# The U jobs behind the third group's keys and values, whose rows return from DRAM, and query norms as row scalars

## The chip, the cores and the metric

The kernel runs on the 8 cores of one Trainium2 chip. Every core runs the same program on its own data and exchanges nothing with the others: cores 0 to 3 hold one half of the sequence and cores 4 to 7 the other, each of them one residue class modulo 4 of the tokens of its half and one of the 8 sample tokens. The metric is the device time of the slowest core in microseconds (us). Changes within 2% of it are treated as no change in the verdicts.

## The reference

```python
h = (rms_norm(x, norm_g) * (1.0 + scale) + shift)
proj = h @ w_in                       # 1024 -> 8192
q, k, v, z_a, u_b, z_b, g_a, g_b = jnp.split(proj, cuts, axis=-1)
q = rms_norm(q.reshape(heads), q_gain[:, None, :]) * (HEAD_DIM ** -0.5)
k = rms_norm(k.reshape(heads), k_gain[:, None, :])
# three head groups x 4 heads x 128, (window, dilation) = (128,1), (512,4), (2048,16)
...
s = jnp.where(valid, einsum(q, k_gathered), -jnp.inf)
...
a = combine_groups(outs, lses)        # the three groups weighted by their softmax denominators
p = pool_mix(u_b, ...)                # trailing means over 2, 4, 8, 16 positions minus the token, a 128x128 map per group
ya = (a * silu(z_a)) @ w_a_out
yb = (p * silu(z_b)) @ w_b_out
m = sigmoid(g_a) * ya + sigmoid(g_b) * yb
return x + gate * (m @ w_out)
```

The program also returns the key and value rows of the prompt (in `kv0`, `kv1`, `kv2`), and for the sample token the shifted state buffers with its own new rows. The combination weighted by the denominators equals one softmax over the keys of all three groups together, and the kernel computes it so.

## The kernel before, in words

All matrices are float32. A projection product is made in three passes over two parts of each operand (a part that is rounded for the fast format, called `wH`, `clsH`, `hH`, and the rest, `wL`, `clsL`, `hL`): `three_pass` issues L1230, L1231 and L1232 for each of 8 slices of the depth, so 24 matmuls a job, of 256 or 258 columns.

The work is a list of 128 **jobs**, made by `plan()`. A job is one product of 24 (at the end 12) matmuls into one of three banks of PSUM (job number modulo 3). The order is K and V of group 0 (jobs 0 to 35), K and V of group 1 (36 to 47), the four **U** jobs of the pooling branch (48 to 51), K and V of group 2 (52 to 59 and 60 to 67), twelve Q jobs, one for each head (68 to 79), four ZB (80 to 83), four ZA (84 to 87), sixteen GA and GB (88 to 103), and the outputs YA, YB, Y. Each of the engines walks the same list in its own program and does its part of job n, n-1, n-2 at its step n; nothing is reordered at run time. Where an engine waits, everything behind it on that engine waits.

- **TensorE**, at step n: the `small` products of the sample row (L1276) for the weights that are split at this step, the product of job n, for a key job two steps back its two transposes (L1341), and so on. A `small` product is followed by `select` (L1286 or L1290), which waits until ScalarE has copied the small result into `rows` (L687). Two small products at one step therefore go hand in hand with ScalarE, and the product of job n comes behind the first `select`.
- **ScalarE**, at step n: copies into `rows`, the high part of the weights (`wH`, L663), then the evacuation of job n from PSUM (V L715, U and gates L740; squares of K L707, of Q L721), then the transposed keys of job n-2 (L755), then the high part of the means (L760).
- **VectorE**: low parts of weights (`wL`, L890), key norms (`kst`, L930 and L938), the `means` of the pooling branch (L980 to L986) at the steps in `MEAN_AT`, the query norms, and in the attention the masking with a running maximum (L1020).
- **GpSimd**: `windows`, the trailing sums that the means need, for the slices k in `POOL_WINDOWS`; afterwards the low parts of the weights of Q, ZB, ZA, YA, YB and Y (L616).
- **SyncE** issues every DMA in one order: at step n the weights whose slot became free with job n (L400; it first waits until the product of job n is done), gate matrices (L438), kept rows of job n-3 (`outputs`, L451 and L460), pieces of the state copy (L478), each of which waits for the product of job n-1.

The pooling branch turns `hH` and `hL` in place into the means: `hL[k]` and `hH[k]` are the inputs of the U jobs. The same memory is later `K2T`, `V2` (keys and values of group 2), `QT`, `mask`, and the two parts of the attention's scores. So before, U comes ahead of group 2, and the first U job needs all eight means.

The attention runs in eight steps (head h, half b of the rows), spread over the 16 jobs ZA to GA5/GB5 (**hooks**). An even hook has, behind its product, the values of the step before and the scores of this step (L1386 to L1391); the odd hook has its product and then the transposes of the exponentials (L1404). In between lie the masking and maximum on VectorE (L1020, L1023) and the exponential on ScalarE (L780).

Query norm before: squares (L721), a matmul with a matrix of ones that gives every row the sum (L1352), square root (L698), reciprocal (L944), and three multiplications into `QT` (L952, L954), for each of the 12 heads.

## Time and profile before

| | |
|---|---|
| runs, median (lowest to highest) | 529.11 us (528.33 to 538.99), 3 runs |
| the profiled execution | 525.73 us |
| its span on the slowest core (core 2) | 523.9 us; all cores 515.6 to 523.9 |
| granted TensorE clock, mean of core 2 | 0.961 of full speed |
| busy: TensorE matmul, VectorE, ScalarE, GpSimd | 461.9, 286.9, 220.4, 164.4 us |
| DMA | 82.93 MB in all, queue busy 50.6% of 16 engines' span |

The profile is of one execution, on its slowest core, and all windows below are us from the start of that span. TensorE has 88% of the span, so a stretch in which it is not busy, or has less than the full clock, is where time can be won or lost.

### The profile page before, as it was taken

How to read it: one execution, taken by the hardware profiler on the slowest of the kernel's cores; microseconds unless marked ns; L12 is line 12 of the kernel's file. 1: busy time of each engine (PE TensorE's matmuls, PEld its weight loads, DVE VectorE, ACT ScalarE, POOL GpSimd, SP SyncE). 2: the span in 40 equal slices, each digit the busy share in tenths (PEclk: the TensorE clock that was granted, in tenths of full speed). 3: DMA queues.
4: the chain of work that ended last, by engine and by line, in shares of the span. 5: the costliest groups of instructions: out<-in, count | busy, mean ns of one | idle time of the engine just before them, and what ended most of it. 6: DMA issues, size and time to landing. Idle time of an engine off the chain costs nothing.

```text
span 523.9 us, 9352 instructions; the slowest of 8 cores (515.6 to 523.9 us)
## 1 busy us (share of the span) xinstructions
PE 461.9 (88%) x3791; PEld 416.5 (80%) x3791; DVE 286.9 (55%) x481; ACT 220.4 (42%) x456; POOL 164.4 (31%) x134
## 2 busy tenths in 40 slices
PE   0648899998999798299999999799999999999797
PEld 0226898998789687298888988689888888899797
DVE  0574877755413999953330037476456565648821
ACT  2234655644421463224443244345654434653330
POOL 0000000190695997000003255557100000077770
PEclk9959899999899989879999999899999999999989
DMA  7999701135312523235944578995543452456431
GB/s 194 323 326 262 248 15 41 28 85 186 107 62 80 182 63 81 91 105 188 296 130 148 168 217 225 274 282 160 205 156 104 138 205 108 145 159 226 155 113 50
DMA packets 28634, 82.93 MB, mean 158 GB/s; under 512 B 4192, under 2 KB 13208, under 8 KB 26304
## 3 DMA queue, kind: packets, MB, share of 16 engines
q1 hardware_dynamic: 28592, 82.34, 50.6%
q8 instruction: 30, 0.49, 0.4%
q14 instruction: 12, 0.10, 0.1%
HBM read 76.49 MB, written 15.82 MB: 176 GB/s over the span
## 4 chain that ended last, share of the span: by engine, by line
PE 61%; DMA 15%; DVE 11%; ACT 4%; issue 4%; SPq 3%; DVEq 0%; ACTq 0%
PE ps L1230 17%; PE ps L1232 16%; PE ps L1231 16%; DMA x_raw<-in_xc 5%; DMA ada_in<-in_ada 4%; DVE means_raw L980 4%; DMA out_kv<-kst 2%; PE ps L1423 2%; DMA gate_in<-in_gada 2%; ACT wH L663 2%; DVE xsq L1117 2%; PE ps L1276 2%; PE ps L1386 2%; ACT xsq L635 1%; PE ps L1404 1%
## 5 line engine op out<-in xcount | busy, mean ns | idle before, releaser
L616 POOL TENSOR_TENSOR wL<-w_raw,wH 128x1024 fp32r<-128x1024 f32 x36 | 87.2, 2436 | 216.2 <-ACT wH L663 216.2
L663 ACT ACTIVATE wH<-w_raw 128x1024 fp32r<-128x1024 f32 (+1 forms) x68 | 80.9, 1203 | 28.3 <-DMA w_raw<-in_ws 28.3
L1230 PE MATMUL ps<-clsH,wH 128*128 128x258 f32 x288 | 86.0, 299 | 1.4 <-DVE QT L954 1.3
L1230 PE MATMUL ps<-wH,hH 128*128 128x256 f32 x288 | 85.2, 296 | 1.1 <-DVE hL L866 1.1
L890 DVE TENSOR_TENSOR wL<-w_raw,wH 128x1024 fp32r<-128x1024 f32 (+1 forms) x32 | 53.9, 1688 | 54.0 <-ACT wH L663 54.0
L1232 PE MATMUL ps<-wL,hH 128*128 128x256 f32 x288 | 82.8, 287 | 0.0
L1231 PE MATMUL ps<-wH,hL 128*128 128x256 f32 x288 | 82.8, 287 | 0.0
L1232 PE MATMUL ps<-clsL,wH 128*128 128x258 f32 x288 | 82.0, 285 | 0.0
L1231 PE MATMUL ps<-clsH,wL 128*128 128x258 f32 x288 | 81.9, 284 | 0.0
L1230 PE MATMUL ps<-wH,clsH 128*128 128x256 f32 x224 | 66.3, 296 | 0.0
L1231 PE MATMUL ps<-wH,clsL 128*128 128x256 f32 x224 | 64.4, 288 | 0.0
L1232 PE MATMUL ps<-wL,clsH 128*128 128x256 f32 x224 | 64.2, 287 | 0.0
L1230 PEld LDWEIGHTS ps<-wH,hH 128*128 128x128 f32 x288 | 56.4, 196 | 4.8 <-issue 4.5
L1230 PEld LDWEIGHTS ps<-clsH,wH 128*128 128x128 f32 x288 | 54.9, 191 | 6.2 <-issue 5.7
L1231 PEld LDWEIGHTS ps<-wH,hL 128*128 128x128 f32 x288 | 56.0, 195 | 0.3
L1232 PEld LDWEIGHTS ps<-wL,hH 128*128 128x128 f32 x288 | 56.2, 195 | 0.0
L1231 PEld LDWEIGHTS ps<-clsH,wL 128*128 128x128 f32 x288 | 55.0, 191 | 0.3
L1232 PEld LDWEIGHTS ps<-clsL,wH 128*128 128x128 f32 x288 | 55.0, 191 | 0.0
L1230 PEld LDWEIGHTS ps<-wH,clsH 128*128 128x128 f32 x224 | 43.8, 196 | 3.3 <-issue 3.3
L944 DVE RECIPROCAL rsq<-rsq 128x258 f32<-128x258 f32 x12 | 21.2, 1766 | 41.9 <-ACT rsq L698 41.9
L1232 PEld LDWEIGHTS ps<-wL,clsH 128*128 128x128 f32 x224 | 43.8, 196 | 0.0
L1231 PEld LDWEIGHTS ps<-wH,clsL 128*128 128x128 f32 x224 | 43.7, 195 | 0.0
(227 smaller groups left out, 883.8 us busy)
## 6 DMA issues: line engine op xcount, KB each, us to landing
w_raw<-in_ws SPq DMA_DIRECT2D x56, 512.0 KB, 4.2
w_raw<-in_ws SPq DMA_DIRECT2D x12, 1024.0 KB, 6.9
ada_in<-in_ada SPq DMA_DIRECT2D x8, 1024.0 KB, 15.4
out_skv<-in_state SPq DMA_DIRECT2D x39, 172.0 KB, 4.4
x_raw<-in_xc SPq DMA_DIRECT2D x3, 1536.0 KB, 21.3
gate_in<-in_gada SPq DMA_DIRECT2D x8, 512.0 KB, 10.1
out_skv<-in_state SPq DMA_DIRECT2D x24, 168.0 KB, 4.3
out_kv<-kst SPq DMA_DIRECT2D x14, 128.0 KB, 5.5
```

What stands on the lines that cost most here:

```text
L616: nc.gpsimd.tensor_tensor(slot_of(wL, n), slot_of(w_raw, n), f32(slot_of(wH, n)), ALU.subtract).then_inc(w_lo_pool, 1)
L663: nc.scalar.activation(slot_of(wH, n), slot_of(w_raw, n), ACT.Copy).then_inc(w_hi, 1)
L890: nc.vector.tensor_tensor(slot_of(wL, n), slot_of(w_raw, n), f32(slot_of(wH, n)), ALU.subtract).then_inc(w_lo, 1)
L944: nc.vector.reciprocal(rsq[:, i % 2, :], rsq[:, i % 2, :]).then_inc(q_rs, 1)
L980: done = nc.vector.scalar_tensor_tensor(means_raw[:, k, w * CW:w * CW + OWN], sums[w][:, 3:WIN], 1.0 / POOLS[w], at[:, 3:WIN, 3], ALU.mult ...
L1117: nc.vector.tensor_tensor(m32[f % 2], tA[f % 2], tB[f % 2], ALU.add).then_inc(m_sum, 1)
L1230: nc.tensor.matmul(out, sH, mvH, start=(i == 0), stop=False)
L1231: nc.tensor.matmul(out, sL, mvH, start=False, stop=False)
L1232: last = nc.tensor.matmul(out, sH, mvL, start=False, stop=(i == len(terms) - 1))
L1276: last = nc.tensor.matmul(out, ts[:, k, :], weights(w_raw, n, k), start=(k < 4), stop=(k >= 4))
L1386: nc.tensor.matmul(bank(3), q(0), k0[:, 0:512], start=True, stop=True)
L1423: nc.tensor.matmul(out, PT[:, a, :], v, start=(a == 0), stop=False)
```

## The change

The jobs of group 2's keys and values move ahead of U, so U becomes jobs 64 to 67, and K and V of group 2 become 48 to 55 and 56 to 63. The memory of `K2T` and `V2` is then still in use for the means. So ScalarE writes the transposed keys and the value rows of group 2 into one of three new buffers (`stage`, one for each third of the 16 jobs). SyncE stores the keys' buffer to a DRAM tensor `k2_dram`; the value rows go only to the output `kv2`, one DMA in place of five. At job Q0+6 (74), when all of it has landed, two DMAs of 1 MB bring `K2T` and `V2` back from DRAM, and the first scores wait for them (`g2_in`). The steps of `MEAN_AT` are spread from 36 to 56 (before 36 to 43), GpSimd makes the windows of slices 3 to 7 (before 3, 4 and 6), and VectorE all low parts of the means. The gate matrices' loads move from jobs 53, 72, 76 to 69, 73, 77, their products from 71, 75, 79 to 72, 76, 79.

The queries: `QT` gets query times gain only. The sum of squares is a matmul with the squares as weights and one column of ones, which gives one number for each row; at the end of the 12 heads one square root and one reciprocal make `rq`, with the sample's own sums in a last matmul. In the attention, `mask_max` scales the scores of each group by that group's column of `rq`, so it is three instructions over 640, 256 and 128 columns.

```diff
     keys_values(1)
+    keys_values(2)
     blocks("U", 4)
-    keys_values(2)
     blocks("Q", GROUPS * HEADS)
...
-        MEAN_AT = [V0_LAST + 1 + i for i in (0, 1, 1, 3, 5, 6, 7, 7)]
+        MEAN_AT = [V0_LAST + 1 + i for i in (0, 1, 1, 4, 8, 12, 16, 20)]
-        POOL_WINDOWS = PRE_ORDER + (3, 4, 6)
-        POOL_LOWS = (3, 4)
+        POOL_WINDOWS = PRE_ORDER + (3, 4, 5, 6, 7)
+        POOL_LOWS = ()
...
-        GATE_LOAD = {first_of("U") + 5: range(GATE_BUFS), Q0 + 4: range(GATE_BUFS, 2 * GATE_BUFS), Q0 + 8: range(2 * GATE_BUFS, KT)}
-        GATE_RUN = {Q0 + 3: range(GATE_BUFS), Q0 + 7: range(GATE_BUFS, 2 * GATE_BUFS), Q0 + 11: range(2 * GATE_BUFS, KT)}
+        GATE_LOAD = {Q0 + 1: range(GATE_BUFS), Q0 + 5: range(GATE_BUFS, 2 * GATE_BUFS), Q0 + 9: range(2 * GATE_BUFS, KT)}
+        GATE_RUN = {Q0 + 4: range(GATE_BUFS), Q0 + 8: range(GATE_BUFS, 2 * GATE_BUFS), Q0 + 11: range(2 * GATE_BUFS, KT)}
...
+                        if g == 2:
+                            sp.wait_ge(kT_evac, KJ[n] + 1)
+                            sp.dma_start(k2_dram[G2J[n]], staged_rows(n)).then_inc(staged[G2J[n] % STAGES], 16)
...
-                            for j in range(CLASSES):
-                                sp.dma_start(V2[QUAD * tile:QUAD * (tile + 1), j, cols], v2_rows(n)[j::CLASSES, :]).then_inc(moved, 16)
+                            sp.dma_start(dst[:, 1, cols], staged_rows(n)).then_inc(staged[G2J[n] % STAGES], 16)
...
+                    if n == Q0 + 6:
+                        for i in range(STAGES):
+                            sp.wait_ge(staged[i], stage_moves(i, len(G2J)))
+                        sp.dma_start(K2T[:, :, :], k2_dram.rearrange("i p x -> p i x")).then_inc(g2_in, 16)
+                        sp.dma_start(V2[:, :, :], rows_of).then_inc(g2_in, 16)
...
+                        if j["g"] == 2:
+                            act.wait_ge(staged[G2J[n] % STAGES], stage_moves(G2J[n], G2J[n]))
                         nc.scalar.activation(dst, bank(n % 3)[:, 0:2 * E], ACT.Copy).then_inc(act_freed, 1)
...
-                    nc.vector.tensor_tensor_reduce(sm[:, s % 2, :], all_scores, mask[:, step_of(s)[1], :], 1.0, -3e38, ALU.subtract, ALU.max,
-                                                   mx[:, s % 2:s % 2 + 1]).then_inc(s_masked, 1)
+                    for g, (a, b) in enumerate(((0, KEYS0), (KEYS0, KEYS0 + 2 * P), (KEYS0 + 2 * P, KEYS))):
+                        done = nc.vector.tensor_tensor_reduce(sm[:, s % 2, a:b], all_scores[:, a:b], mask[:, step_of(s)[1], a:b], rq[:, GROUPS * s + g:GROUPS * s + g + 1],
+                                                              -3e38, ALU.subtract, ALU.max, mx[:, s % 2, g:g + 1])
...
+                    for b in range(2):
+                        at = GROUPS * (2 * h + b) + g
+                        last = nc.tensor.matmul(bank(7)[:, at:at + 1], sq[:, i % 2, b * P:(b + 1) * P], ones[:, 0:1], start=True, stop=True)
```

The order on the engines, at three places. First ScalarE around the first value jobs of group 2. Before, the values (L715) have no small products near them, only weights:

```order
L755 ACTIVATE K2T<-ps 128x8x32
L715 ACTIVATE sza<-ps 128x256
L755 ACTIVATE K2T<-ps 128x8x32
L715 ACTIVATE sza<-ps 128x256
L755 ACTIVATE K2T<-ps 128x8x32
L663 ACTIVATE wH<-w_raw 128x1024 x2
L715 ACTIVATE sza<-ps 128x256 x4
```

The same place in the changed kernel, from the evacuation of K53 (the third last key job); L719 are the value rows, L762 the transposed keys, L698 the copies into `rows`, L767 the last high part of the means:

```order
L762 ACTIVATE stage<-ps 128x256
L719 ACTIVATE stage<-ps 128x256
L762 ACTIVATE stage<-ps 128x256
L719 ACTIVATE stage<-ps 128x256
L762 ACTIVATE stage<-ps 128x256
L698 ACTIVATE rows<-ps 128x128 x2
L674 ACTIVATE wH<-w_raw 128x1024 x2
L719 ACTIVATE stage<-ps 128x256
L767 ACTIVATE hL<-means_raw 128x1032
L719 ACTIVATE stage<-ps 128x256 x3
L698 ACTIVATE rows<-ps 128x128 x2
```

The U weights' small products and their two copies into `rows` now stand behind the second value job (57) and again behind the sixth (61), and each write to `stage` waits for the DMA of the third last one.

Second, SyncE's issues in the Q jobs. Before, from the value rows of job 67 to the weights issued at job 75 (gate matrices at job 72):

```order
L460 DMA out_kv<-sza 128x256
L462 DMA V<-sza 32x256 x4
L478 DMA out_skv<-in_state 16x2752
L400 DMA w_raw<-in_ws 128x1024 x2
L438 DMA gate_in<-in_gada 128x1024 x3
L413 DMA out_pool_p<-gates 15x512
L413 DMA out_spool<-gates 1x512
L478 DMA out_skv<-in_state 16x2688
L400 DMA w_raw<-in_ws 128x1024
L478 DMA out_skv<-in_state 16x2752
L400 DMA w_raw<-in_ws 128x1024 x2
```

And in the changed kernel, from job 71 to 74 (gate matrices at job 73; `k_dram` is `k2_dram`):

```order
L406 DMA w_raw<-in_ws 128x1024 x2
L419 DMA out_pool_p<-gates 15x512
L419 DMA out_spool<-gates 1x512
L484 DMA out_skv<-in_state 16x2688
L406 DMA w_raw<-in_ws 128x1024
L444 DMA gate_in<-in_gada 128x1024 x3
L484 DMA out_skv<-in_state 16x2752
L406 DMA w_raw<-in_ws 128x1024
L513 DMA K2T<-k_dram 128x8x256
```

All eight gate matrices, the mask and the 2 MB that come back are now issued within jobs 68 to 77; before, three gate matrices and the mask were issued at jobs 52 and 53.

Third, VectorE in an attention step. Before:

```order
L1020 ISA sm,tiny<-ps,mask 128x1024
L1020 ISA tiny 128x1
L1023 TENSOR_SCALAR tiny<-tiny 128x1
L890 TENSOR_TENSOR wL<-w_raw,wH 128x1024
L1028 COPY PT<-ps 128x512
```

In the changed kernel:

```order
L1037 ISA sm,tiny<-ps,mask,rq 128x640
L1037 ISA tiny 128x1
L1037 ISA sm,tiny<-ps,mask,rq 128x256
L1037 ISA tiny 128x1
L1037 ISA sm,tiny<-ps,mask,rq 128x128
L1037 ISA tiny 128x1
L1041 TENSOR_REDUCE tiny<-tiny 128x1
L897 TENSOR_TENSOR wL<-w_raw,wH 128x1024
```

One pass over 1024 columns became three passes, and the maximum of three numbers stands where one number was negated.

## Rows read from the trace of the kernel before

**Rows 1.** The page, part 2: TensorE's granted clock in 40 equal slices.

```profile
PEclk9959899999899989879999999899999999999989
```

**Rows 2.** Busy us and counts (x) by stretch, granted clock, DMA share, GB/s.

```profile
core 2: us, PE busy (x) PEld busy (x) DVE busy (x) ACT busy (x) POOL busy (x), PEclk, DMA share, GB/s
150.00:160.00 10.00, 10.00 (x87) 10.00 (x87) 0.15 (x1) 1.16 (x3) 9.25 (x13) 1.00 0.16 46
166.00:243.00 77.00, 61.46 (x525) 54.68 (x523) 64.22 (x89) 30.38 (x68) 39.47 (x29) 0.91 0.37 116
...
220.00:230.00 10.00, 7.07 (x48) 6.26 (x49) 9.31 (x11) 4.06 (x7) 0.00 (x0) 0.58 0.01 2
...
302.00:351.00 49.00, 44.49 (x355) 38.78 (x354) 28.26 (x45) 19.85 (x36) 27.37 (x12) 0.97 0.90 250
245.00:265.00 20.00, 20.00 (x169) 17.98 (x168) 6.80 (x12) 9.44 (x32) 0.00 (x0) 1.00 0.95 302
```

**Rows 3.** TensorE's waits in 166 to 243 us: total, times, longest.

```profile
PE ps L1290 <- ACT rows L687: 10.6, 2, 9.5
PE ps L1341 <- DVE kst L938: 4.9, 3, 3.4
```

**Rows 4.** ScalarE in order of time, 221 to 223 us: start, length, wait ahead.

```profile
221.38 1.06 ACT L760 ACTIVATE hL<-means_raw 128x1032 fp32r<-128x1032 f32 x1 [5.91 <-DVE means_raw L982]
...
222.61 0.27 ACT L687 ACTIVATE rows<-ps 128x128 f32<-128x128 f32 x1
```

**Rows 5.** TensorE's longest wait in 302 to 351 us.

```profile
PE ps L1263 <- DMA gate_in<-in_gada: 3.1, 3, 1.5
```

**Rows 6.** GpSimd's three windows: their first row and their last.

```profile
166.31 2.87 POOL L603 TENSOR_TENSOR x_raw<-hH,hL 128x1036 f32<-128x1036 f32 x1 [5.91 <-PE ps L1232]
...
201.87 0.20 POOL L612 TENSOR_TENSOR means_raw<-means_raw,const 128x4 f32<-128x4 f32 x1
```

**Rows 7.** DMA issues of SyncE, 275 to 283 us: start, length.

```profile
275.13 0.82 SPq L400 DMA_DIRECT2D w_raw<-in_ws  x2
...
277.51 0.58 SPq L451 DMA_DIRECT2D out_kv<-kst  x1
```

**Rows 8.** The kept key and value rows: us from issue to landing.

```profile
DMA to landing us min/median/max: 1.9/4.3/7.2
```

**Rows 9.** Waits in 243 to 302 us.

```profile
ACT sza L715 <- DMA V<-sza: 10.4, 3, 5.9
...
PE ps L1341 <- DVE kst L938: 1.4, 2, 1.1
```

**Rows 10.** DMA issues in 240 to 370 us: count, KB each, median us to landing.

```profile
w_raw<-in_ws SPq DMA_DIRECT2D x23, 512.0 KB, 5.2
gate_in<-in_gada SPq DMA_DIRECT2D x8, 512.0 KB, 10.1
out_skv<-in_state SPq DMA_DIRECT2D x14, 172.0 KB, 5.2
...
mask<-in_mask SPq DMA_DIRECT2D x1, 1024.0 KB, 9.7
```

**Rows 11.** The query sums, and matmuls of one column.

```profile
L1352 PE MATMUL ps<-sq,ones x24: 378/379/797, 305.4 to 354.7; 128*128 128x258 f32 x24
...
L1452 PE MATMUL ps<-ones,kc x8: 169/250/250, 460.3 to 461.0; 128*128 128x1 f32 x8
```

**Rows 12.** The second of eight attention steps, one scores-to-transposes turn.

```profile
381.58 1.23 DVE L1020 CUSTOM_DVE_ANT_0 sm<-ps,mask 128x1024 f32<-128x1024 f32 x1 [1.64 <-PE ps L1391]
...
383.03 1.15 ACT L780 ACTIVATE sm<-sm,tiny 128x1024 f32<-128x1024 f32 x1 [3.78 <-DVE tiny L1023]
...
384.09 0.18 ACT L780 ACTIVATION_READ_ACCUMULATOR sm<-sm,tiny 128x1 f32 x1
...
384.33 0.25 PEld L1404 LDWEIGHTS ps<-const,sm 128*128 128x128 f32 x2
```

**Rows 13.** VectorE on 128 columns out of PSUM; ns min/median/max.

```profile
L1038 DVE TENSOR_SCALAR o_sb<-ps,tiny x8: 350/351/351, 379.6 to 459.3; 128x128 f32<-128x128 f32 x8
```

More of the change, by code:

```diff
@@ L209, in build @@
         rows = sb("rows", [P, 2 * E])
+        stage = sb("stage", [P, 3, 2 * E])
         kss, krs = (sb(n, [P, 3, 2]) for n in ("kss", "krs"))
-        rsq = sb("rsq", [P, 2, CW])
+        rq = sb("rq", [P, 3 * GROUPS * HEADS])
+        qs = sb("qs", [P, 3, GROUPS * HEADS])
         tiny = sb("tiny", [P, 64])
@@ L221, in build @@
         tA, tB, m32 = ([mix_tmp[:, (2 * i + n) * CW:(2 * i + n + 1) * CW] for n in range(2)] for i in range(2 + 1))
-        mx, nm, psum_row, rinv = (tiny[:, 2 * i:2 * i + 2] for i in range(4))
+        nm, psum_row, rinv = (tiny[:, 2 * i:2 * i + 2] for i in range(1, 4))
+        mx = tiny[:, 58:64].rearrange("p (s g) -> p s g", g=GROUPS)
         sc, pT = tiny[:, 8:20], tiny[:, 20:32]
@@ L232, in build @@
         q_dram = nc.dram_tensor("q_dram", [GROUPS * HEADS, E], F32, kind="Internal").ap()
+        k2_dram = nc.dram_tensor("k2_dram", [2 * CLASSES, P, 2 * P], F32, kind="Internal").ap()
         new_dram = nc.dram_tensor("new_dram", [12, 2 * E], F32, kind="Internal").ap()
@@ L262, in build @@
             "sT_done s_neg s_exp p_ready pback_done p_read vw_ready as_done as_ready").split())
-        V2_BUFS = 4
+        STAGES = 3
         stored, copied = sem("stored"), sem("copied")
-        v2_moved = [sem(f"v2_moved{i}") for i in range(V2_BUFS)]
+        staged = [sem(f"staged{i}") for i in range(STAGES)]
+        g2_in, pstate_in = sem("g2_in"), sem("pstate_in")
         dve_step, pool_step = sem("dve_step"), sem("pool_step")
@@ L272, in build @@
         KJ, QJ = in_order("K"), in_order("Q")
-        V2J = {n: i for i, n in enumerate(n for n in jobs_of("V") if JOBS[n]["g"] == 2)}
-        v2_rows = lambda n: sza[:, V2J[n] % V2_BUFS, 0:2 * E]
+        G2J = {n: i for i, n in enumerate(n for n in jobs_of("K", "V") if JOBS[n]["g"] == 2)}
+        staged_rows = lambda n: stage[:, G2J[n] % STAGES, :]
+        stage_moves = lambda i, before: 16 * sum(j % STAGES == i % STAGES for j in range(before))
         SMALLS = [n for n, u in enumerate(UNITS) if u["row"] is not None or u["kind"] == "U"]
@@ L562, in _ @@
                 sp.wait_ge(copied, 16 * (len(pieces) + 1))
-                for i in range(V2_BUFS):
-                    sp.wait_ge(v2_moved[i], 16 * (1 + CLASSES) * len(V2J) // V2_BUFS)
                 for i in range(3):
@@ L726, in _ @@
                         func = {"U": ACT.Copy, "ZB": ACT.Silu, "ZA": ACT.Silu}.get(kind) or (ACT.Copy if hook_at[n] < RAW_HOOKS else ACT.Sigmoid)
-                        if kind == "ZA" and f == 0:
-                            for i in range(V2_BUFS):
-                                act.wait_ge(v2_moved[i], 16 * (1 + CLASSES) * len(V2J) // V2_BUFS)
                         if kind == "U" and f == 0:
@@ L1390, in scores @@
                         at = b * P + QUAD * j
-                        last = nc.tensor.matmul(bank(4)[QUAD * j:QUAD * (j + 1), 512 - P:], QT[:, 2 * HEADS + h, at:at + QUAD], K2T[:, h, j, :], start=True, stop=True)
+                        keys = K2T[:, h // 2 * CLASSES:(h // 2 + 1) * CLASSES, h % 2 * P + QUAD * j:h % 2 * P + QUAD * (j + 1)]
+                        out = bank(4)[QUAD * j:QUAD * (j + 1), 512 - P:].rearrange("p (t m) -> p t m", m=QUAD)
+                        last = nc.tensor.matmul(out, QT[:, 2 * HEADS + h, at:at + QUAD], keys, start=True, stop=True)
                     last.then_inc(s_done, 1)
@@ L1415, in values @@
                         pe.wait_ge(act_freed, freed_count[max(j["n"] for j in JOBS if j["kind"] == "V")])
-                        for i in range(V2_BUFS):
-                            pe.wait_ge(v2_moved[i], 16 * (1 + CLASSES) * len(V2J) // V2_BUFS)
+                        pe.wait_ge(g2_in, 32)
                     if s:
```

108 lines of the change are left out of this document (60 added, 48 removed).

## The prediction

> **What bounds the kernel now.** I read the granted clock of the page first: of 40 slices it is low in the fourth, and otherwise clearly only around the eighteenth [rows 1]. Each slice is 13.1 us, so that is 220 to 235 us. Then the table by stretches [rows 2]. A stretch with nothing in the way (150 to 160 us) has 87 matmuls in 10 us, 0.115 us each. From 166 us, where the last job of group 0 is done, to 243 us, where the last U job is, there are 525; at that rate they are 60.3 us of the 77. About a quarter of them are small ones that take about half that time, so the true loss is some 17 to 20 us. The waits name it: TensorE waited 9.5 us for one copy into `rows`, and 3.4 us for one key norm [rows 3]. ScalarE's order of time says why the copy was late: it stood behind the high part of the last mean, which had waited 5.91 us for VectorE when it began at 221.38 us [rows 4]. Then the clock: 220 to 230 us has 7.07 us of busy TensorE but 48 matmuls, where 61 would fit, at a granted clock of 0.58, between the levels of 2.4 and 1.2 GHz. So the wait costs another 13 x 0.115 = 1.5 us behind itself.
>
> The other loose stretch is the Q jobs: 302 to 351 us, 355 matmuls, which at 0.115 us are 40.8 us [rows 2]. TensorE's named waits there are 3.1 us for gate matrices [rows 5]; the DMA share is 0.90.
>
> **The change part by part.**
>
> **1. U later (a gain).** The means need not be ready at job 48 any more but at job 64, some 50 us later. GpSimd took from 166.31 to 202.07 us for three windows [rows 6], so 12 us each, and five take 60 us, to 226 us. The steps of `MEAN_AT` ask for them at jobs 40, 44, 48, 52, 56: the last two at about 228 and 240 us, behind the windows. What goes is the 9.5 us, its clock loss, the second copy's 1.1 us and the shorter key waits. What stays is the 3.4 us with its own clock loss of under 1 us: it comes of means 0 to 2, which stand at the same steps. From 17 to 20 us less 4 are 13 to 16; I take -14.5.
>
> **2. Staging through three buffers (a new wait).** What is late next is ScalarE, in the value jobs. Buffer i is written again three jobs later. Value row 56 needs the buffer of key 53, whose transposed copy is only made at ScalarE's step 55. In the trace the same place of group 2 is at 275 to 286 us (its jobs have numbers higher by 4). SyncE is held until product 55 is done, then issues 1 MB of weights from 275.13 us, and its next rows with a state piece among them until 277.51 us [rows 7]. The changed kernel has stores of `k2_dram` among them, and the one in question is issued at about 277.5 too. Ahead of it in the queue lie 1.05 + 5 x 0.13 MB or so, at about 300 GB/s 5.5 us; I put its landing at 282.5, when value 56 had been done for 4.3 us. From there it is a loop: value 56 copied, key 54 copied (0.38 us each), its DMA issued (0.1), landed, value 57 copied, key 55 copied, and only then the first copy into `rows` of the U weights. With an uncongested landing of 2.6 us the copy starts at 286.8, and the small product that it belongs to is done at 283.3: TensorE waits 3.8 us with the product of job 58 behind it, the same pair of lines as the 9.5 us of today. At job 62 a like pair waits for values 59 to 61, each behind the DMA of the job three before, with SyncE held at job 59 until its product is done: 1.4 us. With 1 us for the clock that is +6. Landing times of such rows are 1.9 to 7.2 us [rows 8]. With 1.9 the first wait is 1.1 us and the second goes, +1; with 7.2 the loop is one DMA longer by 4.6 and the second wait comes too, +10. Before, ScalarE waited 10.4 us for these buffers as well, but TensorE only 1.4 us in the stage [rows 9], because no small product stood there.
>
 The trace has 1.9 at the least and 4.3 in the middle, so it agrees only where the queue is idle.
>
> **3. The Q jobs' DMA (about nothing, from both sides).** From product 68 to the last two gate matrices, ahead of the matmuls behind product 79, the queue must move 10 weights of 0.524 MB, 8 gate matrices of as much, the 1.05 MB mask, 0.26 MB for the pooling map, 2.10 MB of `K2T` and `V2`, some 7 pieces of state at 0.176: 14.0 MB [rows 10]. That it moves in order is seen in the landing of a gate matrix, 10.1 us for what takes 1.7 alone [rows 10]. The same piece of time before is 302 to 351 us: 250 GB/s at a share of 0.90, so 278 GB/s if it were full; 245 to 265 us had 302 at 0.95, or 318 [rows 2]. So 14.0 MB take 44 to 50.5 us; in the middle 47.3, with 1.5 us for the landing and 1 for the matmuls 49.8. Before it was some 48.5. The matmuls alone would need 41, so what VectorE and SyncE gain here (12 long reciprocals, 32 issues fewer) is hidden behind the queue: TensorE stands before gate matrices 6 and 7, behind the 2.1 MB, for some 6 us. I take +2 with the clock. The lower end is 46.5 us, -2, and another -2 if the clock stays up; the upper is 53, +4.5, and 1.5 for the clock: -4 to +6.
>
> **4. Query sums.** A product of 258 columns, two passes of 0.38 us that overlap by nearly half, becomes two products of one column, four passes. Eight such passes of L1452 start between 460.3 and 461.0 us [rows 11], 0.1 us each, so 0.4 stands against some 0.45: nothing.
>
> **5. The masking (a loss).** In an attention step the exponential's last row ends at 384.09 + 0.18 = 384.27, and the transposes begin at 384.33 [rows 12]: TensorE has 0.06 us to spare, and ScalarE and VectorE are the ones that set the turn. One pass of 1024 columns takes 1.23 us, one of 128 takes 0.35 [rows 12, 13]: 0.97 ns a column and 0.22 us at rest. Three passes of 640, 256 and 128 are 1.66 us. So +0.43 less 0.06, eight times: +3.0 us. If such passes overlap by half of the rest it is +1; if the scale from memory costs a further 0.25 us each step it is +5. Nothing speaks for a gain.
>
> The Trainium skill, "VectorE: DVE Perf Modes", section on the TRN2 errata, warns that many small tiles pay the latency each time; it puts 120 cycles on a source in PSUM, 0.125 us at 0.96 GHz, by which the step would grow by 0.25 and the part cost 1.5 us. The rows here have 0.22, and they decide.
>
> **Sum.** -14.5 + 6 + 2 + 3 = -3.5 us: 522.2 for an execution like the profiled one (525.73), and since that one lies 3.4 below the median of 529.11, 525.6 as a median; I say 525.5. A measurement of this kernel tells little under 2%, 10.6 us, from no change.
>
> **The rivals.**
>
> **A. Both new waits stay hidden.** For it: every one of them is a queue that I rebuilt from landing times, and the rows of group 2 had four buffers and 32 more issues before without holding TensorE. Against: the hand in hand of ScalarE and TensorE is in the program's order. Then -14.5 + 1 - 4 + 2 = -15.5: 513.6.
>
> **B. The queue gets slower, and the kernel with it (slower).** One mechanism: gate matrices 6 and 7 stand behind 2.1 MB, on all eight cores at once. It decides from the rate: at 250 GB/s, the mean of today's stretch, the 14.0 MB take 56, and with landing and matmuls 58.5, +10, and with a wait of 15 us the clock falls as at 220 us, +2. The sum is -14.5 + 6 + 12 + 3 = +6.5: 535.6. With the staging as I take it, it is slower than before below some 270 GB/s. For it: 278 is what the full queue had; against: 318 in the other full stretch.
>
> **C. U's means still hold.** Five windows on GpSimd run beside VectorE longer, and each of `MEAN_AT` waits in VectorE's order for a window with key norms behind it. If windows take 14 us instead of 12, mean 4 and 5 come late and hold keys of group 2: 5 us of the gain are lost, 530.6. Against: 12 us were measured beside a busier VectorE.
>
> **How the numbers follow.** The forecast has 0.45, A 0.30, B 0.18, C 0.07. The forecast's own range is 516 to 534. A reaches from 510 to 518, and two thirds of it lie above 512; B from 531 to 541. So 512 to 537 leaves 0.10 of A and 0.06 of B out. Faster by over 2%, under 518.5: nine tenths of A and a sixth of the forecast, 0.34. Slower by over 2%, above 539.7: a third of B, 0.06. Within: 0.60.
>
> **What the profile would show.** (1) No wait for `rows` over 2 us between 190 and 225 us, U's products at about 285 to 300 us. (2) A wait for `rows` (now L698) of 2 to 6 us at job 58, with ScalarE's `stage` behind DMA. (3) A DMA share near 1.0 from job 68 to 80 and one long wait for `gate_in` at its end. (5) A wait of 0.3 to 0.5 us ahead of the transposes in each of the eight steps, behind three masking rows. I am wrong if the queue moves over 330 GB/s there, if the stage buffers land in under 2 us, or if the clock falls in the Q jobs for long.

## The result, and the profile after

The changed kernel is **slower**: 536.85 us in the median (535.24 to 537.53, 4 runs) against 528.72 us before (526.59 to 538.99, 4 runs) on the same chip. The ratio is 1.0178, with a 95% interval of 1.0138 to 1.0219. Whether that is more than 2%, the interval leaves open. In some executions of any kernel here the cores of one die have a lower granted clock and take some per cent longer; the ratios leave these out and the medians do not. I had said 525.5, so the size is 11 us off and the sign is wrong; the time lies just inside the range, and rival B, which I gave 0.18, comes nearest.

The page after is that of core 4, the slowest. A slice is 13.4 us. What is new in the clock's row [rows 1] are the low slices 20, 21 and 23 (254 to 281 and 294 to 307 us) and 27 (348 to 361 us); the low place of before, at its slices 17 and 18, is gone.

```profile
span 534.7 us, 9373 instructions; the slowest of 8 cores (524.8 to 534.7 us)
PE 465.7 (87%) x3817; PEld 422.0 (79%) x3817; DVE 257.5 (48%) x477; ACT 218.8 (41%) x447; POOL 176.4 (33%) x150
PEclk9969899999899899999789899969999999999989
```

To see where the time went I cut the execution at four places that all kernels have: GpSimd's first window on `x_raw` (the end of job 35), the first query sum (behind product 69), the first product of the pooling map (behind product 81), the first scores. One core says too little, since cores of one execution differ by 2 to 4 us in a stage; so the table has the median of the eight cores in each kernel's profiled execution. Over all the kernels below, a stage of the same code still moved: by up to 3 us in the first two stages, by 1 us in the query jobs and by 0.5 us in the attention.

| stage | before | after | difference | my terms |
|---|---|---|---|---|
| up to the end of job 35 | 163.3 | 162.7 | -0.6 | 0 |
| jobs 36 to 69 | 139.4 | 137.9 | -1.5 | -14.5 + 6 = -8.5 |
| query jobs | 50.8 | 60.0 | +9.2 | +2 |
| to the first scores | 10.6 | 10.5 | -0.1 | 0 |
| attention and the rest | 155.4 | 157.8 | +2.4 | +3 |

So the attention is about as forecast, the query jobs are 7 us worse, and jobs 36 to 69 are 7 us worse.

One thing in the table isn't a cost. The sample row's part of the pooling, 16 products of one column, takes 1.9 us of TensorE (258.6 to 260.5 us in core 2 before). It comes four jobs behind the last U job, so with U later it moved from jobs 36 to 69 into the query jobs. Half of its lines, before and after, in core 2:

```profile
L1359 PE MATMUL ps<-const,gates x8: 245/245/266, 258.6 to 260.1; 15*128 15x1 f32 x8
```

```profile
L1385 PE MATMUL ps<-const,gates x8: 245/245/266, 306.5 to 307.9; 15*128 15x1 f32 x8
```

**Jobs 36 to 69.** TensorE's waits in that stretch of core 4 answer to [rows 3] and [rows 9]: the 9.5 us for `rows` is gone from its old place, but two waits of about 3 us for the same pair of lines have come at jobs 58 and 62, and a third at job 66, named "issue".

```profile
PE ps L1361 <- DVE kst L945: 8.1, 4, 4.6
PE ps L1310 <- ACT rows L698: 6.1, 2, 3.2
PE ps L1250 <- issue: 2.8, 1, 2.8
```

ScalarE's waits in the same stretch show what they come from: it stood 30.5 us before `stage` buffers, the longest 11.0 us. The 2.8 us "issue" belongs there too: product 66 waits for the copy of value 63, which waited 10.96 us for the DMA of value 60.

```profile
ACT stage L719 <- DMA out_kv<-stage: 21.2, 3, 11.0
...
ACT stage L719 <- DMA k_dram<-stage: 9.3, 2, 6.9
```

Only a part of such a wait is the transfer. SyncE stores the rows of job n-3 at its step n, behind the weights of that step, and for the weights it waits until product n is done. Value 60 was copied by 275.3 us (the first row is values 59 and 60). Its store was issued at 285.91, behind the weights of 285.05, and value 63, which needs the same buffer, was copied at 293.04:

```profile
274.59 0.72 ACT L719 ACTIVATE stage<-ps 128x256 f32<-128x256 f32 x2 [9.95 <-DMA out_kv<-stage]
...
285.05 0.82 SPq L406 DMA_DIRECT2D w_raw<-in_ws  x2
285.91 0.43 SPq L468 DMA_DIRECT2D out_kv<-stage  x1
...
293.04 0.39 ACT L719 ACTIVATE stage<-ps 128x256 f32<-128x256 f32 x1 [10.96 <-DMA out_kv<-stage]
```

Behind each of the three, the table by stretches (columns as in [rows 2]) shows the clock below full speed; the fourth row is the query jobs, the fifth what follows their longest wait.

```profile
255.00:262.00 7.00, 5.40 (x37) 4.95 (x38) 2.36 (x2) 3.00 (x6) 0.00 (x0) 0.57 0.35 87
275.00:282.00 7.00, 5.74 (x45) 5.01 (x45) 2.36 (x2) 3.34 (x7) 0.00 (x0) 0.76 0.08 30
292.00:298.00 6.00, 4.48 (x25) 4.51 (x26) 0.00 (x0) 2.83 (x5) 3.00 (x2) 0.72 0.68 235
302.00:355.00 53.00, 43.96 (x384) 41.20 (x383) 7.61 (x28) 17.71 (x28) 27.21 (x13) 0.97 0.97 292
356.00:362.00 6.00, 5.81 (x36) 4.54 (x29) 1.13 (x5) 0.42 (x1) 2.57 (x2) 0.51 0.18 74
```

**The query jobs.** The waits after 307 us, where [rows 5] had 3.1 us in three, the longest 1.5:

```profile
PE ps L1283 <- DMA gate_in<-in_gada: 9.6, 4, 8.3
```

Before, TensorE also waited in these jobs for VectorE's query norms (`QT`), which [rows 5] leave out: 2.4 us in the median of the eight cores, the longest wait 1.8 us. The changed kernel has no such wait. Core 4 before:

```profile
PE ps L1230 <- DVE QT L954: 2.4, 2, 1.8
```

The reader sees the cause in SyncE's order of time: the keys' and the values' read back are issued at 329 us, the last two gate matrices at 344.10 us behind them, and TensorE gets gate matrix 6 only at 355.37 us. The landings in the list of DMA issues (us, last column) are 12.9 and 19.1 us for the two megabytes.

```profile
329.20 0.43 SPq L513 DMA_DIRECT2D K2T<-k_dram  x1
329.67 4.02 SPq L515 DMA_DIRECT2D V<-out_kv  x1
...
344.10 1.84 SPq L444 DMA_DIRECT2D gate_in<-in_gada  x2
```

```profile
K2T<-k_dram SPq DMA_DIRECT2D x1, 1024.0 KB, 12.9
V<-out_kv SPq DMA_DIRECT2D x1, 1024.0 KB, 19.1
```

**The attention.** The second step's turn, which answers to [rows 12]. The passes begin 0.80 and 0.41 us apart, so each seam overlaps by some 0.08 us; from the first pass to the exponential it is 1.79 us, where it was 1.45. The transposes' weight load now has a wait, 0.28 us.

```profile
390.52 0.88 DVE L1037 CUSTOM_DVE_ANT_0 sm<-ps,mask,rq 128x640 f32<-128x640 f32 x1 [1.65 <-PE ps L1422]
...
391.32 0.48 DVE L1037 CUSTOM_DVE_ANT_0 sm<-ps,mask,rq 128x256 f32<-128x256 f32 x1
...
391.73 0.35 DVE L1037 CUSTOM_DVE_ANT_0 sm<-ps,mask,rq 128x128 f32<-128x128 f32 x1
...
392.12 0.16 DVE L1041 TENSOR_REDUCE tiny<-tiny 128x1 f32<-128x3 f32 x1
392.31 1.15 ACT L787 ACTIVATE sm<-sm,tiny 128x1024 f32<-128x1024 f32 x1 [4.12 <-DVE tiny L1041]
393.37 0.19 ACT L787 ACTIVATION_READ_ACCUMULATOR sm<-sm,tiny 128x1 f32 x1
...
393.60 0.53 PEld L1435 LDWEIGHTS ps<-const,sm 128*128 128x128 f32 x5 [0.28 <-ACT sm L787]
```

### The profile page after: what moved, and what is told of

Read it like the earlier page. It is cut to its first block, busy times and chain, and to the rows that moved or that the text cites. A ratio compares the mean times of both kernels' runs of the same rounds, so it can differ in the third digit from the quotient of the medians.

```text
span 534.7 us, 9373 instructions; the slowest of 8 cores (524.8 to 534.7 us)
## 1 busy us (share of the span) xinstructions
PE 465.7 (87%) x3817; PEld 422.0 (79%) x3817; DVE 257.5 (48%) x477; ACT 218.8 (41%) x447; POOL 176.4 (33%) x150
## 3 DMA queue, kind: packets, MB, share of 16 engines
q1 hardware_dynamic: 29776, 84.44, 49.9%
## 4 chain that ended last, share of the span: by engine, by line
PE 58%; DMA 18%; DVE 11%; ACT 5%; issue 4%; SPq 3%; DVEq 0%; ACTq 0%
PE ps L1250 15%; PE ps L1252 14%; PE ps L1251 14%; DMA x_raw<-in_xc 5%; DMA gate_in<-in_gada 4%; DMA ada_in<-in_ada 4%; DVE means_raw L996 3%; PE ps L1453 2%; DVE sm L1037 2%; ACT sm L787 2%; PE ps L1435 2%; DVE xsq L1135 2%; PE ps L1415 2%; PE ps L1296 1%; ACT xsq L646 1%
## 5 line engine op out<-in xcount | busy, mean ns | idle before, releaser
L1250 PE MATMUL ps<-wH,clsH 128*128 128x256 f32 x224 | 67.4, 301 | 0.0
L600 POOL CAST clsH<-hH 128x256 fp32r<-128x256 f32 x8 | 5.1, 642 | 101.2 <-DVE hL L859 101.2
## 6 DMA issues: line engine op xcount, KB each, us to landing
ada_in<-in_ada SPq DMA_DIRECT2D x8, 1024.0 KB, 15.5
out_kv<-kst SPq DMA_DIRECT2D x14, 128.0 KB, 4.9
```

The source lines that it names most:

```text
L1250: nc.tensor.matmul(out, sH, mvH, start=(i == 0), stop=False)
```

## The experiments

My theory after the result: two queues cost what the change gains, the three staging buffers with 7 to 9 us (the waits and the clock behind them), and the 2.1 MB ahead of the last gate matrices with 9. The rivals: that U's late place is itself worth little, and that the query jobs are longer because of the new small products. All experiments start from the changed kernel. In four of them (e1_bufs7, e2_k2late, e7_half and e4_mask1) everything but one suspected cost stays.

| kernel | median us | ratio to before (95%) | jobs 36 to 69 | query jobs | attention and rest |
|---|---|---|---|---|---|
| after | 536.85 | 1.0178 (1.0138 to 1.0219) | 137.9 | 60.0 | 157.8 |
| e1_bufs7 | | | 128.6 | 60.9 | 157.7 |
| e1r_bufs7 | 528.59 | 1.0011 (0.9982 to 1.0039) | 128.0 | 60.8 | 157.7 |
| e2_k2late | 527.22 | 0.9987 (0.9948 to 1.0027) | 135.8 | 49.8 | 158.1 |
| e3_both | 520.41 | 0.9869 (0.9772 to 0.9966) | 129.4 | 50.1 | 157.7 |
| e3r_both | 520.92 | 0.9843 (0.9802 to 0.9884) | 130.2 | 49.9 | 157.7 |
| e4_mask1 | 534.2 | 1.0133 (1.0067 to 1.0200) | 134.9 | 59.8 | 155.8 |
| e5_all | 518.66 | 0.9802 (0.9761 to 0.9843) | 128.4 | 50.7 | 156.4 |
| e6_uearly | 535.52 | 1.0143 (1.0095 to 1.0190) | 141.8 | 50.4 | 158.1 |
| e7_half | 534.46 | 1.0091 (1.0053 to 1.0129) | 137.2 | 55.8 | 157.7 |
| e8_filler | 535.67 | 1.0147 (1.0113 to 1.0181) | 136.3 | 58.0 | 158.2 |

The stages are medians of eight cores, in us. The time of e1_bufs7 has no interval, so it is left out here; e1r_bufs7 is the same kernel, run again for its time.

**Seven staging buffers.** Four more buffers lie in the memory of `mixed`, which is unused until U's jobs are done.

```diff
-        STAGES = 3
+        BUF = (0, 1, 2, 3, 4, 5, 6, 0, 1, 3, 4, 5, 6, 2, 0, 1)
+        STAGES = 7
...
-        staged_rows = lambda n: stage[:, G2J[n] % STAGES, :]
+        buf_of = lambda n: BUF[G2J[n]]
+        staged_rows = lambda n: stage[:, buf_of(n), :] if buf_of(n) < 3 else mixed[:, buf_of(n) - 3, 0:2 * E]
```

> The changed kernel with seven stage buffers in place of three: four of them lie in the memory of the U rows, which is idle from job 37 to job 63. Theory (staging is the cause): ScalarE's waits for the stage buffers go, and with them TensorE's waits of 3.2, 2.8 and 2.8 us at jobs 58, 62 and 66 and the stretches at 1.2 GHz behind each, some 3 us each. Jobs 36 to 69, 141.0 us from the end of job 35 in the changed kernel, shrink by 13 to 17 us, and the total goes from 1.018 of before to 0.985 to 0.995. Rival (the landing is not what held ScalarE, or the saved time only makes TensorE meet the busy DMA queue of the Q jobs earlier): the total gains under 5 us, to 1.01 or more, and the wait ahead of gate matrices 6 and 7 grows by what the staging gave.

Measured: jobs 36 to 69 took 128.6 us, 9.3 less than after and 10.8 less than before; the other stages are as after, within what a stage moves. The expected 13 to 17 us, and with them the ratio of 0.985 to 0.995, were missed: I had sized them by core 4, whose stage in the changed kernel is 140.9 us where the median is 137.9. Core 2's waits in that stage:

```profile
PE ps L1365 <- DVE kst L949: 8.2, 4, 3.8
PE ps L1300 <- DMA w_raw<-in_ws: 1.6, 3, 0.8
PE ps L1314 <- ACT rows L700: 0.8, 2, 0.4
```

The waits for `rows` are down from 10.6 us before to 0.8, so nothing holds U's row products any more. The same core of the kernel before, and this one, over the whole stage:

```profile
166.30:305.40 139.10, 122.19 (x1040) 110.95 (x1039) 76.79 (x117) 54.56 (x137) 48.94 (x33) 0.95 0.47 145
```

```profile
169.30:297.60 128.30, 117.64 (x1023) 106.70 (x1023) 70.23 (x102) 55.70 (x138) 61.77 (x50) 0.99 0.49 152
```

TensorE's busy time fell by 4.6 us. Of these, 1.9 are the 16 products that moved to the query jobs (1040 products against 1023), so about 2.7 us are the clock's, which rose from 0.95 to 0.99. With 9.8 us of waits for `rows` that makes 12.5 us. But the waits for key norms grew by 1.9 (6.3 to 8.2) and 1.6 us for weights came: 9.0 us stay, and 10.9 with the moved products, which is the stage's 10.8.

> The seven-buffer kernel again, for a time with an interval. By its stages in the first look (jobs 36 to 69 took 128.6 us in the median core, against 137.9 in the changed kernel and 139.4 before; the query jobs 60.9, since the wait ahead of the gate matrices stays): 529 us, ratio 1.00 to 1.005. The rival, that the seven buffers gain nothing over three: 536 to 537.

Measured: 528.59 us, ratio 1.0011. Against the changed kernel's 1.0178 that is 1.7%, 8.8 us, the price of three buffers instead of seven. The rival is out. Over all kernels with this stage's code, three buffers gave 134.9 to 137.9 us (four kernels) and seven 128.0 to 130.2 (five), 7.5 us apart in the mean: 9.3 is the upper end.

**The read back behind the last gate matrices.** The two transfers move from job 74 to job 78.

```diff
-                    if n == Q0 + 6:
+                    if n == Q0 + 10:
```

> The changed kernel with the two 1 MB loads of the third group's keys and values issued at job 78 in place of 74, so behind the last gate matrices. Theory (gate matrices 6 and 7 wait behind these 2.1 MB): the wait of 8.3 us ahead of them falls to 0 to 2 us, and the half clock behind it (27 matmuls in 350 to 360 us) goes too; the Q jobs lose 9 to 12 us and the total comes to 0.995 to 1.002 of before. Rival (the queue is simply full, the order does not matter): ZA's weights, now behind the 2.1 MB, hold ScalarE and TensorE instead at jobs 82 to 84, and the gain is under 3 us.

Measured: 527.22 us. The wait for gate matrices in the query jobs is down from 9.6 us to one of 0.6 (the slowest core of each; 8.6 to 1.0 in the median of the eight), and the stage takes 49.8 us instead of 60.0, less than the 50.8 of before.

```profile
PE ps L1283 <- DMA gate_in<-in_gada: 0.6, 1, 0.6
```

The small products of the new query sums are all still there, and so are the 1.9 us of moved products, so neither can be what made the stage longer than before.

**Half of it.** Only the values' megabyte moves behind.

```diff
                         sp.dma_start(K2T[:, :, :], k2_dram.rearrange("i p x -> p i x")).then_inc(g2_in, 16)
+                    if n == Q0 + 10:
+
+                        for i in range(STAGES):
+                            sp.wait_ge(staged[i], stage_moves(i, len(G2J)))
                         rows_of = t["kv2"][:, :, 1, :].rearrange("t p e -> (t p) e").rearrange("(m j) e -> m j e", j=CLASSES)
```

> The changed kernel, but the values' 1.05 MB are read back behind the last gate matrices, and only the keys' 1.05 MB ahead of them. Theory that the gate matrices wait for bytes ahead of them on the queue: about half of the 8.3 us wait stays (3 to 5 us), part of the clock's loss behind it goes, and the query jobs take 54 to 56 us instead of 60.0 (and 49.8 with both behind): 531 to 533 us. Rival one, that the wait is for the keys' transfer alone because of its small pieces: 536 as the changed kernel. Rival two, that 1 MB fits in the slack of the queue: 527.

Measured: 55.8 us in the query jobs, the middle of the expected 54 to 56, and a wait of 4.3 us in all in the slowest core. The ratio to before, 1.0091, lies half way between 0.9987 (all behind) and 1.0178 (all ahead). The median, 534.46, is a little above the expected 531 to 533, as its ten runs spread widely; by the ratio it is 532.4. The cost goes with the bytes ahead on the queue: neither rival, that only the keys' transfer counts or that 1 MB costs nothing, gives this middle value.

```profile
PE ps L1287 <- DMA gate_in<-in_gada: 4.3, 2, 3.9
```

**Both cures.**

> Both edits together: seven stage buffers and the late load. If the two costs are separate, the gains add: 22 to 28 us from the changed kernel, 0.965 to 0.978 of before, near what moving U was worth (14.5 us) less the masking. If the freed stretch pushes the Q jobs into the full queue, 5 us or more of the sum of the single gains are missing.

> The kernel with both cures again (seven staging buffers; the third group's keys and values read back behind the last gate matrices), now with more rounds, since its interval ran from 0.977 to 0.997. If the two waits of the changed kernel are what made it slower, and what stays of the change is a gain: 520 us, ratio 0.98 to 0.99. The rival, that the fast rounds of before were luck and the cured kernel is no better than before: ratio 0.995 or more.

Measured: 520.41 and 520.92 us. The cures gave 0.0167 and 0.0191 of ratio one by one and 0.0335 together (e3r_both), against a sum of 0.0358, so within the intervals they add. The first expectation, a ratio of 0.965 to 0.978, was missed, as the 13 to 17 us for the buffers were; the second, 0.98 to 0.99, was met. What is left is a gain of 1.6% over before.

**U back ahead of the third group's keys and values.** With the read back late, and the means' schedule of before. The sample row's 16 products stay in the query jobs.

```diff
-    keys_values(2)
     blocks("U", 4)
+    keys_values(2)
...
-        MEAN_AT = [V0_LAST + 1 + i for i in (0, 1, 1, 4, 8, 12, 16, 20)]
+        MEAN_AT = [V0_LAST + 1 + i for i in (0, 1, 1, 3, 5, 6, 7, 7)]
...
-        POOL_WINDOWS = PRE_ORDER + (3, 4, 5, 6, 7)
-        POOL_LOWS = ()
+        POOL_WINDOWS = PRE_ORDER + (3, 4, 6)
+        POOL_LOWS = (3, 4)
```

> The changed kernel with the read back behind the last gate matrices (527.2 us), and U's four jobs put back ahead of the third group's keys and values, with the schedule of the means that the kernel before has; the staging through DRAM and the row scalars stay. The first theory: U's late place is worth the 9 to 11 us that the seven-buffer kernel gained in jobs 36 to 69 over before; the time is then 535 to 539, TensorE waits some 10 us again ahead of U's row products, jobs 36 to 69 take 145 or so instead of 135.8. The rival: the staging waits and the wait ahead of U lie in the same slack (the queue drains while U is late), so that putting U back costs little: 527 to 531.

Measured: 535.52 us, and 141.8 us in the stage instead of 135.8. The long wait is back, in core 2:

```profile
PE ps L1310 <- ACT rows L698: 11.5, 2, 10.5
```

So with three buffers U's late place is worth 6.0 us in the stage (8 us in the median times). That is less than the 9 to 11 of my theory, and the stage stayed under the 145 us that I had put. A part of the staging waits lies in the same slack as the wait that the late place removes: with U early the staging adds only some 4 us (141.8 against 139.4 before, which holds the 1.9 us of moved products), with U late 7.5 to 9.3. The rival's 527 to 531 is far off.

**One masking pass.** The first group's query scale is used for all three groups of keys, so that one pass over 1024 columns does.

```diff
-                    for g, (a, b) in enumerate(((0, KEYS0), (KEYS0, KEYS0 + 2 * P), (KEYS0 + 2 * P, KEYS))):
+                    for g, (a, b) in enumerate(((0, KEYS),)):
```

> The changed kernel with one masking pass over 1024 columns and a negation, as before, in each attention step; the scale of the first group is used for all three groups, so the scores of the others are not scaled rightly. Theory (the three passes set the turn): TensorE's wait of 0.28 us ahead of the transposes goes in each of eight steps, 2.1 to 2.5 us in all, ratio 0.004 to 0.005 lower than the changed kernel's. Rival (something else in the attention, such as the new reading pattern of the keys of group 2, made the steps longer): the steps stay at 11.2 us and the gain is under 1 us.

Measured: 534.2 us and 155.8 us in the attention, against 157.8 after and 155.4 before. Two of the 2.4 us come back; the last 0.4 may be the scale read from memory, or nothing, as it is inside the scatter.

**Work put where TensorE waits.** To tell the waits from the clock behind them: the same waits, but the engine isn't idle in them.

```diff
+                def keep_busy(count):
+
+                    for _ in range(count):
+                        nc.tensor.matmul(bank(7)[:, 384:512], ones[:, :], ident, start=True, stop=True)
...
+                        if n in (58, 62) and i != small_at[n][-1]:
+                            keep_busy(12)
                         select(i)
...
+                        if n == 66:
+                            keep_busy(12)
                         product(n)
...
+                        if k == 2 * GATE_BUFS:
+                            keep_busy(32)
                         gate(k)
```

The fillers overwrite a quarter of U's rows in that bank, so the pooled states of this kernel aren't the reference's.

> The changed kernel with work put in where TensorE waits: 12 products of 128x128 (f32, some 0.22 us each, results unused) ahead of each of the three waits of about 3 us in jobs 58, 62 and 66, and 32 of them ahead of the 8.3 us wait for gate matrix 6. Nothing that is waited for comes earlier. Theory that a good part of what these waits cost is paid behind them, in matmuls at the lower clock after an idle engine (granted 0.57 in 255 to 262, 0.76 in 275 to 282, 0.72 in 292 to 298, 0.51 in 356 to 362, some 9 to 10 us at full speed): the granted clock stays near 1 there, jobs 36 to 69 take 3 to 5 us less than 137.9, the query jobs 2 to 3 less than 60.0, and the time is 530 to 532. The rival, that the slow stretches have another cause (the DMA load, or operands), and that only the waits themselves count: 536 to 538.

Measured: the granted clock behind the four places is 1.00 in core 4, where it was 0.57, 0.76, 0.72 and 0.51.

```profile
256.00:263.00 7.00, 5.29 (x54) 4.53 (x53) 2.80 (x7) 1.40 (x5) 0.00 (x0) 1.00 0.45 164
276.00:283.00 7.00, 7.00 (x83) 6.48 (x82) 1.41 (x2) 3.44 (x7) 0.00 (x0) 1.00 0.20 75
292.00:298.00 6.00, 6.00 (x54) 6.00 (x54) 0.00 (x0) 2.91 (x6) 2.81 (x2) 1.00 0.77 234
355.00:361.00 6.00, 6.00 (x53) 6.00 (x52) 1.35 (x5) 3.36 (x5) 1.00 (x2) 1.00 0.31 101
```

That settles the cause of these four slow stretches in this core: the engine's own idleness, not the DMA load or the operands. The time, 535.67 us, missed the expected 530 to 532, and its interval overlaps that of the changed kernel, so the gain isn't shown by it. The stages are 1.6 and 2.0 us shorter, of which only the 2.0 of the query jobs are more than the stage moves. The reason for the small sum is seen in core 2, where the waits for `rows` and "issue" in jobs 36 to 69 were only 3.5 and 0.6 us in the changed kernel (first fence), while the 36 fillers there take 8.3 us (0.23 each): I had sized them by core 4. TensorE's busy time over the stage, without the fillers, is 127.92 - 8.3 = 119.6 us, against 122.25 in the same core of the changed kernel; in the query jobs it is 56.40 - 7.3 = 49.1 against 50.98. The clock's part is thus 2.6 and 1.9 us in this core, an estimate from the fillers' 0.23 us. The first two fences are core 2 of the changed kernel, its waits and its two stages; the third is core 2 with the fillers.

```profile
PE ps L1310 <- ACT rows L698: 3.5, 2, 2.0
PE ps L1250 <- issue: 0.6, 1, 0.6
```

```profile
162.30:299.70 137.40, 122.25 (x1024) 110.29 (x1023) 68.17 (x102) 55.21 (x138) 62.47 (x50) 0.94 0.46 144
299.70:358.80 59.10, 50.98 (x422) 46.85 (x421) 8.82 (x34) 20.41 (x30) 28.23 (x13) 0.88 0.85 265
```

```profile
164.30:303.20 138.90, 127.92 (x1096) 115.80 (x1095) 69.38 (x102) 55.49 (x138) 61.70 (x50) 0.98 0.46 141
303.20:361.00 57.80, 56.40 (x486) 52.76 (x485) 8.83 (x34) 20.34 (x30) 28.27 (x13) 0.97 0.89 274
```

**The best version.** Both cures, and the masking in four passes of which the first starts when the first 512 columns of scores are done.

```diff
-                    dve.wait_ge(s_done, s + 1)
+                    dve.wait_ge(s_first, s + 1)
...
-                    for g, (a, b) in enumerate(((0, KEYS0), (KEYS0, KEYS0 + 2 * P), (KEYS0 + 2 * P, KEYS))):
+                    for i, (g, a, b) in enumerate(((0, 0, 512), (0, 512, KEYS0), (1, KEYS0, KEYS0 + 2 * P), (2, KEYS0 + 2 * P, KEYS))):
+                        if i == 1:
+                            dve.wait_ge(s_done, s + 1)
```

> The cured kernel, and the masking of each attention step in four passes (512, 128, 256 and 128 columns), of which the first starts when the first 512 columns of scores are done, not when all are. In the changed kernel the step's three passes take 0.88, 0.48 and 0.35 us with about 0.08 of overlap at each seam; with one pass fewer columns apart the run came out 2.6 us shorter. Theory that the masking is on the step's path: of 1.55 us behind the last scores about 1.0 stay, so the 16 steps give back 3 to 7 us, and the time is 514 to 518. Rival, that the step is bound elsewhere (by TensorE's own products and the wait for the exponential, which only begins earlier) or that VectorE is late for the first pass anyway: 519 to 522, no difference from the cured kernel.

Measured: 518.66 us, ratio 0.9802, the fastest of all here, 2.0% below before. That lies between the expected 514 to 518 and the rival's 519 to 522. The attention takes 156.4 us, 1.3 less than with three passes; I expected 3 to 7. A step's rows (core 0) say where the rest went:

```profile
368.37 0.75 DVE L1043 CUSTOM_DVE_ANT_0 sm<-ps,mask,rq 128x512 f32<-128x512 f32 x1 [0.60 <-PE ps L1421]
...
369.41 0.35 DVE L1043 CUSTOM_DVE_ANT_0 sm<-ps,mask,rq 128x128 f32<-128x128 f32 x1 [0.28 <-PE ps L1428]
...
370.67 1.15 ACT L791 ACTIVATE sm<-sm,tiny 128x1024 f32<-128x1024 f32 x1 [3.59 <-DVE tiny L1047]
371.73 0.19 ACT L791 ACTIVATION_READ_ACCUMULATOR sm<-sm,tiny 128x1 f32 x1
...
372.16 0.90 PEld L1441 LDWEIGHTS ps<-const,sm 128*128 128x128 f32 x8
```

From the first pass behind the last scores to the exponential it is 1.26 us instead of 1.79. But the exponential's last row ends at 371.92, and the transposes begin at 372.16 without a wait: TensorE is now the later one, with 0.24 us, and more than 0.3 us of the 0.53 can't be had. The interval doesn't part this kernel from e3r_both (0.9761 to 0.9843 against 0.9802 to 0.9884); the attention's 1.3 us do, as this stage otherwise moved by 0.5 us, but they are all that speaks for this kernel.

## Why the prediction was wrong, by its own steps

**1, U later, forecast -14.5.** The mechanism was right and the size too large. What it takes away in core 2 is 9.8 us of waits and about 2.7 us of clock (e1_bufs7). What the profile was to show came: there is no wait for `rows` between 190 and 225 us after, and U's products stand at 281.6 to 293.7 us in core 2 and 284.9 to 300.6 in core 4. What I left out is that the path moves to the next: key norms and a weight load took 3.5 us of it back even without staging waits. So 9.0 us stay; with the products that only moved to another stage it is 10.8 by the table. One reading was wrong, without effect on the sum: the first low slice of the clock in [rows 1] is the third, not the fourth.

**2, staging, forecast +6.** This step failed by its size. Its mechanism was right, and both waits came at the named jobs, 58 and 62. But they were 3.2 and 2.8 us in core 4, not 3.8 and 1.4, and a third wait, of 2.8 us, came at job 66, where product 66 waits for a copy that waits for a buffer; I had followed the loop only as far as job 62. And I gave the clock 1 us in all. Seven buffers show the price: 9.3 us in the stage (7.5 in the mean over all kernels with its code), 8.8 us by the ratios, of which TensorE's busy time (122.25 to 117.64 us for the same products, core 2 of each) is 4.6 us. The fillers account for 2.6 of these 4.6 us; the rest stays open. The lower bound was wrong too: by the terms shown, a landing of 1.9 instead of 2.6 us makes the first wait 3.1 us, not 1.1.

Landings explain a part. In core 4 after, the values' rows took 6.5 us in the median and 1.8 at the least, and the keys' 3.9, where I used 2.6 for an uncongested queue. The other part is the order of issue: value 60's store waited for SyncE from 275.3 to 285.91 us, and I had looked for that delay only at job 59. No run here issues the stores ahead of the weights, so what that alone would give is not shown. The Trainium skill, "DMA: Bandwidth & Descriptors", section "Anatomy of one DMA", whose roughly 2 us I had weighed, fits only the fastest of them, and its figures are for DMAs that GpSimd issues, where here SyncE does; by the rows a busy queue sets the landing.

**3, the query jobs' queue, forecast +2.** This is the step that failed most: +9.2. The queue did as I said. It moved 292 GB/s at a share of 0.97, near the 296 that I took, and TensorE stood before gate matrices 6 and 7, by 8.3 us where I had put 6. Two things were wrong. The bytes were too few: 292 GB/s for 53 us are 15.5 MB, not 14.0, and the 1.5 MB are 5 us. And the comparison was: I held the queue's 49.8 us against the 48.5 of before and against "41 for the matmuls alone", as if there were 8 us of cover under the queue. In the median of the eight cores TensorE was busy for 46.7 of the 50.8 us before, at the full clock, and idle for 4.1: 2.4 for `QT` and 1.2 for gate matrices. Core 2's row of that stage before:

```profile
305.40:358.00 52.60, 48.08 (x380) 41.97 (x379) 33.49 (x54) 23.45 (x40) 28.51 (x12) 0.97 0.89 251
```

The new query norms take the 2.4 us away, and the 16 moved products bring 1.9 back; I had called the first hidden behind the queue, and the second is not in my sum. So the changed kernel has less cover still: in e3r_both TensorE is busy for 47.7 of 49.9 us at the full clock, in e2_k2late for 48.9 of 49.8. Nearly all that the queue was late by came on top, with 1.9 us of clock: after the change TensorE is idle for 9.0 us in the median, 8.6 of them for gate matrices, and busy for 50.9. The 0.115 us of a clean stretch left out the query sums and gate products, which are longer, and the stretch that I had multiplied it for ended before product 81. Rival B had the right mechanism and place, a queue too slow for gate matrices 6 and 7, and its 535.6 is 1.3 us off. But it was put as a matter of the rate, decided below 270 GB/s; the rate was 292 and the wait came all the same. That its time comes so near is luck: its sum has 14.5 us for U's late place, where 9 to 11 were measured, 6 for the staging, where it is 7.5 to 9.3, and 12 for the query jobs, where it is 9.2.

**4, the query sums, forecast 0.** Right for TensorE: from the last product ahead of a query sum to the second behind it pass 0.67 us before (321.72 to 322.39, core 2) and 0.69 us in e3r_both (319.16 to 319.85, core 2), both at the full clock.

**5, the masking, forecast +3.** Measured +2.4, of which 2.0 go with one pass instead of three. The step has the 0.28 us wait ahead of the transposes, a little under the 0.3 to 0.5 of the forecast; the passes overlap by 0.08 us at each seam, which I had only as a lower bound. The Trainium skill, "VectorE: DVE Perf Modes", section on the TRN2 errata, by whose 120 cycles this part would have come to 1.5 us, is a little low here: the rows have the way from the first pass to the exponential grow from 1.45 to 1.79 us, by 0.34 a step where those cycles make it 0.25.

Of the rivals, A is shown wrong by the waits themselves, and C by the missing wait for `rows` at 190 to 225 us and ahead of U.

With the measured sizes in their place the sum is -10.8 + 9.3 + 9.2 + 2.4 = +10.1 by stages (the moved 1.9 us stand in the first term and in the third), less 0.6 ahead of them and 0.1 behind the query jobs; the medians differ by 8.1 and the profiled spans by 10.8.

## What to carry to other kernels

Before a transfer is hidden under a stretch of matmuls, take that stretch's own bound from the same instructions, small ones included: a stage in which TensorE is nearly always busy has little cover, and what the queue is late by beyond it counts once as a wait and once more in part as lower clock behind it. Count too what the change itself moves into the stage or takes out of it: here 1.9 us of products went in and 2.4 us of waits came out. In-order queues make the order of issue the cheapest cure: moving two transfers behind the ones that are needed first was worth 9.6 us, and touched no instruction on a computing engine. A chain of buffers must be followed to its last user, not to the first wait found, and a buffer's time includes the wait for its store to be issued.

## What the hardware showed that I had not expected

Behind waits of 3.2, 2.8 and 2.8 us the granted clock read 0.57, 0.76 and 0.72 over the next 6 to 7 us, matmuls starting 0.21 us apart instead of 0.12. With products of 128x128 in the same place, it read 1.00. In core 2, whose waits were shorter, the staging still cost 4.6 us of TensorE's busy time, of which the fillers account for 2.6.

The stage grew with the bytes ahead of the gate matrices: 49.8, 55.8 and 60.0 us for 0, 1.05 and 2.10 MB, some 5 us for each, where 1.05 MB at 292 GB/s alone are 3.6 us; the clock's 1.9 us for the whole explains a part of the difference, and the rest stays open.
